# Differential attention: units 0 to 3 started further under the last value projection

**Profile.** The page is one execution under the profiler, slowest core; times in us unless marked ns, Lnnn a source line. Parts: engine busy times, 40 slices in busy tenths (PEclk is TensorE's granted clock), DMA queues, the critical chain, the costliest instruction groups (busy, mean ns, idle before and its releaser), DMA issues.

```text
span 659.1 us, 10778 instructions
## 1 busy us (share of the span) xinstructions
PE 632.2 (96%) x3614; PEld 527.6 (80%) x3614; DVE 535.7 (81%) x987; ACT 417.0 (63%) x815; POOL 24.1 (4%) x70
## 2 busy tenths in 40 slices
PE   8999989999999999999999999979999999999995
PEld 7998656678878888888887888757878888888894
DVE  4588598957899888888888547796889888888897
ACT  6554377827676666666667464664866666666665
POOL 2100000000000000000003000060000000000000
PEclk9999999999999999999999999999999999999998
DMA  8766020126355555555525545206446555555531
GB/s 285 272 241 223 9 119 2 66 87 266 142 198 204 190 193 191 191 190 190 187 71 191 193 157 176 115 2 223 163 164 218 195 184 188 191 190 187 188 116 65
DMA packets 21441, 109.12 MB, mean 166 GB/s; under 512 B 2592, under 2 KB 2976, under 8 KB 12448
## 3 DMA queue, kind: packets, MB, share of 16 engines
q1 hardware_dynamic: 21120, 108.48, 45.5%
q10 hardware_dynamic: 288, 0.22, 0.1%
HBM read 107.64 MB, written 1.05 MB: 165 GB/s over the span
## 4 chain that ended last, share of the span: by engine, by line
PE 74%; DVE 16%; ACT 3%; issue 2%; DMA 2%; POOL 2%; SPq 0%; DVEq 0%; ACTq 0%; POOLq 0%
PE psU L586 18%; PE psA L419 12%; PE psA L420 11%; PE psA L421 11%; PE psU L591 9%; DVE win_lo L1588 2%; DMA stage_out<-in_w_ffn_out 2%; DVE arena L1616 2%; DVE stat L1863 2%; DVE win_lo L1499 2%; DVE arena L1892 1%; PE psU L430 1%; PE psU L800 1%; PE psU L785 1%; DVE wout_lo L1606 1%
## 5 line engine op out<-in xcount | busy, mean ns | idle before, releaser
L586 PE MATMUL psU<-hA,win_hi 128*128 128x512 f32 x608 | 190.8, 395 | 0.0
L591 PEld LDWEIGHTS psU<-hA,win_lo 128*128 128x128 f32 x608 | 114.2, 188 | 26.6
L591 PE MATMUL psU<-hA,win_lo 128*128 128x256 f32 x608 | 119.4, 278 | 0.0
L1588 DVE TENSOR_TENSOR win_lo<-stage,win_hi 128x1024 fp32r<-128x1024 f32 x87 | 106.1, 1221 | 1.3 <-ACT win_hi L1143 1.3
L586 PEld LDWEIGHTS psU<-hA,win_hi 128*128 128x128 f32 x608 | 95.3, 189 | 2.8
L1143 ACT ACTIVATE win_hi<-stage 128x1024 fp32r<-128x1024 f32 x90 | 94.2, 1050 | 2.7 <-DMA stage<-in_w_ffn_in 2.6
L1499 DVE TENSOR_TENSOR win_lo<-stage,win_hi 128x1024 fp32r<-128x1024 f32 (+3 forms) x57 | 63.5, 1153 | 21.1 <-ACT win_hi L1075 20.9
L1616 DVE SCALAR_TENSOR_TENSOR arena<-arena,prm 128x255 f32<-128x255 f32 (+1 forms) x168 | 77.2, 481 | 3.7 <-ACT arena L1155 0.7
L419 PE MATMUL psA<-wout_hi,act_hi 128*128 128x512 f32 x176 | 69.5, 395 | 2.7 <-DVE act_lo L1655 2.5
L420 PE MATMUL psA<-wout_lo,act_hi 128*128 128x512 f32 x176 | 68.7, 390 | 0.0
L421 PE MATMUL psA<-wout_hi,act_lo 128*128 128x512 f32 x176 | 68.5, 389 | 0.0
(11 more groups left out here) (261 smaller groups left out, 1065.6 us busy)
## 6 DMA issues: line engine op xcount, KB each, us to landing
stage<-in_w_ffn_in SPq DMA_DIRECT2D x44, 1024.0 KB, 5.4
stage_out<-in_w_ffn_out SPq DMA_DIRECT2D x44, 516.0 KB, 3.5
stage<-in_w_kv SPq DMA_DIRECT2D x8, 1024.0 KB, 4.8
stage<-in_w_group SPq DMA_DIRECT2D x4, 1024.0 KB, 6.8
stage<-in_w_nsa_out SPq DMA_DIRECT2D x4, 1024.0 KB, 5.0
stage<-in_w_dq SPq DMA_DIRECT2D x4, 1024.0 KB, 4.8
stage<-in_w_dout SPq DMA_DIRECT2D x4, 1024.0 KB, 4.8
stage<-in_w_phi SPq DMA_DIRECT2D x2, 1024.0 KB, 4.8
```

The costliest lines, as they stand in the source:

```text
L586: mm(o, win_hi[:, slot, cs], hA[:, k, :, :].rearrange("p a q -> p (a q)"), start=k == 0, stop=False)
L591: last = mm(o[:, 0:S], win_lo[:, slot, cs], hA_hi[:, k2, :], start=False, stop=k2 == KT - 1)
L1588: last = dve.tensor_tensor(win_lo[:, slot, cs], stage[:, slot, cs], win_hi[:, slot, cs].bitcast(F32), sub)
```

**Starting point.**

| | before |
|---|---|
| time, median of 3 | 663.11 us |
| span of the profiled execution | 659.1 us |
| TensorE busy | 632.2 us (96%) |
| VectorE busy | 535.7 us (81%) |
| ScalarE busy | 417.0 us (63%) |
| GpSimd busy | 24.1 us (4%) |
| chain that ended last | PE 74%, DVE 16%, ACT 3% |

**Reference program.**

```python
kv = rmsnorm(x, kv_norm_g) @ kv_w            # keys (8 heads x 2 x 64), values (8 x 128)
q = (h @ w_q).reshape(B, S, DIFF_HEADS * 2, DIFF_QK_DIM)
...
s = jnp.einsum('bqhcd,bkhcd->bhcqk', qb, k) * scale
mask = kpos[None, :] <= t[:, None]
p = masked_softmax(s, mask[None, None, None])
a = p[:, :, 0] - lam * p[:, :, 1]
return jnp.einsum('bhqk,bkhd->bqhd', a.astype(v.dtype), v)
...
o = rmsnorm(o, subln_g) * (1.0 - lam_init)
return o.reshape(B, S, DIFF_V_W) @ w_out
```

**Modification.** The projection takes a table of functions to call after given k tiles. In the last value projection, scores of unit 2 come after k tile 1 (before: between the halves), the turns of units 0 and 1 between the halves, the products of unit 0 after k tile 5 and the scores of unit 3 after k tile 6 (all three before: behind the projection). Units 2 and 3 use the banks of `psA` that this projection leaves free, and later units alternate from there. VectorE and ScalarE take their parts of these units between the halves of the splits for chunks C_KV + 11 and C_DO. In VectorE's loop a turn was out_heads(u - 2), copy to `aT` of u, maxima of u + 3, mixing of u + 2; it becomes out_heads(u - 2), mixing of u + 1, copy of u, maxima of u + 2. ScalarE's loop keeps exponentials of u + 2 ahead of the squares of u - 2.

```diff
--- before.py
+++ after.py
@@ -103,6 +103,11 @@
 
 C_EARLY = 8
 PHI_PIECES = {3: (0,), 4: (1,), 5: (2,), 7: (3,), 9: (4, 5), 10: (6,), 11: (7,)}
+
+
+def pair_of(u):
+
+    return 0 if u == 2 else (u + 1) % 2
 
 
 def loads_of(n):
@@ -432,7 +437,7 @@
                     if t == TT - 1 and k % 2 == 1:
                         last.then_inc(sem["xT_bank"], 1)
 
-            def project(s0, h_hi, h_lo, out, width, k_tiles, h_waits=None, between=None, early=None):
+            def project(s0, h_hi, h_lo, out, width, k_tiles, h_waits=None, between=None, after={}):
 
                 for half in range(2):
                     if s0 == C_KV:
@@ -460,8 +465,8 @@
                         for t in range(TT):
                             last = three(out[t], h_hi[:, kk, t * P:(t + 1) * P], h_lo[:, kk, t * P:(t + 1) * P],
                                          wh[:, k, :], wl[:, k, :], kk == 0, kk == 2 * k_tiles - 1)
-                        if kk == 1 and early is not None:
-                            early()
+                        if kk in after:
+                            after[kk]()
                     last.then_inc(sem["in_used"], 1)
                     if half == 0 and between is not None:
                         between()
@@ -711,7 +716,7 @@
                     pe_.wait_ge(sem["proj_act"], g - 1)
                     pe_.wait_ge(sem["proj_dve"], g - 1)
                 project(2 * g, hA_hi, hA_lo, [psA[:, 2 * (g % 2) + t, 0:width] for t in range(TT)], width, 4,
-                        0 if g == 0 else None, (lambda: q_transposes(range(4, 8))) if g == 5 else None, x_rest if g == 0 else None)
+                        0 if g == 0 else None, (lambda: q_transposes(range(4, 8))) if g == 5 else None, {1: x_rest} if g == 0 else {})
                 if g == 1:
 
                     pe_.wait_ge(sem["proj_act"], 1)
@@ -936,16 +941,17 @@
                 hp, t = u // TT, u % TT
                 nk = (t + 1) * P
 
-                banks = psU[:, u, :, :] if u < 2 else psA[:, 2 * (u % 2):2 * (u % 2) + 2, :]
-                if u == 0:
+                banks = psU[:, u, :, :] if u < 2 else psA[:, 2 * pair_of(u):2 * pair_of(u) + 2, :]
+                if u < 2:
                     pe_.wait_ge(sem["dq_act"], 2)
                     pe_.wait_ge(sem["dq_dve"], 2)
-                if 2 <= u < 4:
-                    pe_.wait_ge(sem["proj_act"], NG + 3 + u)
-                    pe_.wait_ge(sem["proj_dve"], NG + 3 + u)
-                if u >= 4:
-                    pe_.wait_ge(sem["dnegmax"], u - 1)
-                    pe_.wait_ge(sem["dprobs"], 4 * (u - 1))
+                elif u in (2, 4):
+                    pe_.wait_ge(sem["proj_act"], NG + 4 + u // 2)
+                    pe_.wait_ge(sem["proj_dve"], NG + 4 + u // 2)
+                else:
+                    last_user = 2 if u == 3 else u - 2
+                    pe_.wait_ge(sem["dnegmax"], last_user + 1)
+                    pe_.wait_ge(sem["dprobs"], 4 * (last_user + 1))
                 for e in range(2):
                     h = 2 * hp + e
                     for c in range(2):
@@ -956,20 +962,6 @@
                     bank = banks[:, c, :].rearrange("p (e k) -> p e k", e=2)
                     last = mm(bank[:, :, t * P:nk], identb[:, :], cmask2, start=False, stop=True)
                 last.then_inc(sem["dscores"], 1)
-
-            for g in range(6):
-                if g >= 2 and g != 5:
-                    pe_.wait_ge(sem["proj_act"], NG + g - 1)
-                    pe_.wait_ge(sem["proj_dve"], NG + g - 1)
-                if g == 5:
-
-                    diff_scores(0)
-                    diff_scores(1)
-                    pe_.wait_ge(sem["proj_act"], NG + 4)
-                    pe_.wait_ge(sem["proj_dve"], NG + 4)
-                hh, hl = (hB_hi, hB_lo) if g in (2, 3) else (hA_hi, hA_lo)
-                project(C_KV + 2 * g, hh, hl, [psA[:, 2 * (g % 2) + t, :] for t in range(TT)], 512, 4,
-                        {0: 2 * KT, 2: 3 * KT}.get(g), {3: dk_transposes, 4: dq_transposes, 5: lambda: diff_scores(2)}.get(g))
 
             def diff_transpose(u):
 
@@ -994,11 +986,27 @@
                                   start=b == 0, stop=b == t)
                 last.then_inc(sem["do_bank"], 1)
 
+            def first_transposes():
+
+                diff_transpose(0)
+                diff_transpose(1)
+
+            for g in range(6):
+                if g >= 2 and g != 5:
+                    pe_.wait_ge(sem["proj_act"], NG + g - 1)
+                    pe_.wait_ge(sem["proj_dve"], NG + g - 1)
+                if g == 5:
+
+                    diff_scores(0)
+                    diff_scores(1)
+                    pe_.wait_ge(sem["proj_act"], NG + 4)
+                    pe_.wait_ge(sem["proj_dve"], NG + 4)
+                hh, hl = (hB_hi, hB_lo) if g in (2, 3) else (hA_hi, hA_lo)
+                project(C_KV + 2 * g, hh, hl, [psA[:, 2 * (g % 2) + t, :] for t in range(TT)], 512, 4,
+                        {0: 2 * KT, 2: 3 * KT}.get(g), {3: dk_transposes, 4: dq_transposes, 5: first_transposes}.get(g),
+                        {1: lambda: diff_scores(2), 5: lambda: diff_pv(0), 6: lambda: diff_scores(3)} if g == 5 else {})
+
             ND = DH // 2 * TT
-            diff_transpose(0)
-            diff_transpose(1)
-            diff_scores(3)
-            diff_pv(0)
             for u in range(2, ND):
                 if u + 2 < ND:
                     diff_scores(u + 2)
@@ -1391,6 +1399,10 @@
             ffn(0, C_F0, 1)
 
 
+            def diff_banks(u):
+
+                return psA[:, 2 * pair_of(u):2 * pair_of(u) + 2, :]
+
             h_hi(hA_hi, O_KG, 2)
             norm(2, x_new(2))
             h_hi(hB_hi, O_AG + KT, 2, 2 * KT, range(KT // 2))
@@ -1425,11 +1437,16 @@
                     for i in range(0, 4, 2):
                         act.wait_ge(sem["dq_bank"], i + 1)
                         act.activation(qrT[:, 2 * i:2 * i + 2, :].rearrange("p m q -> p (m q)"), free_banks[i], ACT.Copy, scale=SCALE).then_inc(sem["dq_act"], 1)
+                if c == 9:
+                    split(C_KV + 11, (0,))
+                    exps(0, 0, "d", free_diff, psU[:, 0, :, :])
+                    split(C_KV + 11, (1,))
+                    exps(1, 1, "d", free_diff, psU[:, 1, :, :])
                 if c == 10:
-
-                    for u in range(2):
-                        exps(u, u, "d", free_diff, psU[:, u, :, :])
-                if c < 11 and c != 1:
+                    exps(2, 0, "d", free_diff, diff_banks(2))
+                    split(C_DO)
+                    exps(3, 1, "d", free_diff, diff_banks(3))
+                if c < 9 and c != 1:
                     split(C_KV + c + 2)
                 if c == 0:
                     h_hi(hB_hi, O_AG + KT, 2, 2 * KT, range(KT // 2, KT))
@@ -1444,13 +1461,12 @@
                     act.wait_ge(sem["do_ready"], 2 * u + e + 1)
                     act.activation(arena[:, 3072 + (2 * u + e) * P:3072 + (2 * u + e + 1) * P], o_tok[:, t, h, :], ACT.Square,
                                    accum_out=sq_sub[:, t * DH + h:t * DH + h + 1]).then_inc(sem["do_sq"], 1)
-            for u in range(ND):
+            for u in range(2, ND):
                 if u + 2 < ND:
-                    exps(u + 2, u % TT, "d", free_diff)
-                if u >= 2:
-                    head_squares(u - 2)
-                if u in (1, 3):
-                    split(C_DO + 1, (u // 2,))
+                    exps(u + 2, u % TT, "d", free_diff, diff_banks(u + 2))
+                head_squares(u - 2)
+                if u in (3, 5):
+                    split(C_DO + 1, (u // 2 - 1,))
             def heads_hi(b):
 
                 act.wait_ge(sem["oT2_bank"], b + 1)
@@ -1992,6 +2008,24 @@
                     p0 = probs[:, u % 2, 0, e, 0:nk]
                     dve.scalar_tensor_tensor(p0, probs[:, u % 2, 1, e, 0:nk], fac[:, u, e:e + 1], p0, ALU.mult, ALU.add).then_inc(sem["dmixed"], 1)
 
+            def out_heads(u):
+
+                hp, t = u // TT, u % TT
+                dve.wait_ge(sem["do_bank"], u + 1)
+                dve.tensor_copy(o_tok[:, t, 2 * hp:2 * hp + 2, :].rearrange("p h d -> p (h d)"), psO[:, u % 2, 0:2 * DV]).then_inc(sem["do_ready"], 2)
+
+            def copy_aT(u):
+
+                nb = u % TT + 1
+                dve.wait_ge(sem["dT_bank"], u + 1)
+                if u >= 2:
+                    dve.wait_ge(sem["do_bank"], u - 1)
+                dve.tensor_copy(aT[:, u % 2, :, 0:nb, :], psT[:, u % 2, :].rearrange("p (e b q) -> p e b q", e=2, b=2)[:, :, 0:nb, :]).then_inc(sem["dT_ready"], 1)
+
+            def diff_banks(u):
+
+                return psA[:, 2 * pair_of(u):2 * pair_of(u) + 2, :]
+
             for c in range(12):
                 g = c // 2
                 if c == 1:
@@ -2011,7 +2045,7 @@
                     for i in range(1, 4, 2):
                         dve.wait_ge(sem["dk_bank"], i + 1)
```

(41 more changed lines are left out.)

**Effect.** The kernel now needs 0.66% more time.

The changed kernel took 667.12 us (median of 8 runs, 665.47 to 667.72) against 662.83 us before (8 runs on the same chip): a ratio of 1.0066, 95% interval 1.0046 to 1.0086.

The account below looks back on a forecast made before the run. VectorE was taken to set the pace; 6.4 us for units 4 to 7 and about 2 for drains, less moved work and slack, made about 6, plus up to 1 for GpSimd: 669.0 us forecast, range 666.2 to 671.2.

Parts of the forecast that it names:

- The named rival: VectorE's loop: exponentials overlap with its other work after all, the moved work shows, 661.6 us; chance of faster 0.06.
- The pace of the loop: VectorE's loop: maxima, exponentials, mixing and copies follow one another, 8.9 to 9.1 us for a pair against 5.8.
- the count of the steps: Loop over units 4 to 7: the slower pace is charged for two pairs of units, costing 6.4 us.
- the terms ahead of unit 4: Before the loop's unit 4: its scores wait for both drains of the last projection, about 2 us.
- the moved work and slack: Ahead of unit 4: 1 to 2 us of moved work, and slack, set against the added costs.
- the 6 of the sum: End of the attention loop: the first turn of the heads comes about 6 us later than before.
- the worth of the moved work: Under the last value projection: VectorE's loop sheds about 2.8 us, by work alone worth 1 to 2 us.
- GpSimd's part: GpSimd's norm of the second pair of heads, behind unit 3's squares, may add up to 1 us.

**Why the prediction was right on the time, and where its sum was not.**

**The main cause.** The loop handles the attention in units, each a pair of heads by 128 queries. For each unit VectorE finds the maxima of the scores, ScalarE makes the exponentials, and VectorE mixes them. The change put each unit's mixing right behind its own maxima, with one copy of 0.41 us between, so in the loop VectorE waits for ScalarE's exponentials of that same unit: four waits, 5.8 us in all, none before. Three of them, 4.12 us, lie between the maxima of unit 4 and those of unit 7, a stretch that takes 12.56 us in place of 8.51. The clearest price is read between two kernels that both have the moved work and differ in this order alone, with the last copies of the value projection (its drains) put first in both: 668.22 us with the new order, 662.49 with the order put back (the kernel before took 662.44 and 662.33 us beside them). The new order alone, put into the kernel before, also made VectorE wait for exponentials (9.2 us) and took 672.94 us. But that loop works one unit further ahead, and TensorE's products there wait 11.1 us for late copies against 0.2 us in the changed kernel, so its loss of 10.6 us is no measure of the change.

**A second cause lies under the first.** In the changed kernel the last drains of the value projection stand behind unit 3's exponentials on ScalarE and a half split on VectorE, and hold the scores of unit 4 for 2.48 us. With the order alone put back the kernel still took 666.10 us, with the drains alone put first 668.22, with both 662.49, which the runs do not tell from the time of before. Either one is enough to keep most of the loss: with the new order, mixing of unit 3 fills VectorE's time during the wait for the drains; with the old order that slot is an idle 2.25 us.

**The direction and the time.** Slower, 669.0 us with 666.2 to 671.2, was forecast; 667.12 was measured. The named rival, that the exponentials overlap with other work and the kernel takes 661.6 us, did not come about.

**The pace of the loop** was read nearly rightly: 8.9 to 9.1 us for a pair of units forecast, 8.66 measured from the maxima of unit 4 to those of unit 6 (5.79 before). The waits of single units, 1.2 us for narrow and 1.67 for wide ones, are what remains of exponentials of 1.5 and 1.9 us.

**What failed: the count of the steps.** The prediction charged two whole pairs, 6.4 us. The loop gained only three slower steps, units 4 to 5, 5 to 6 and 6 to 7, together 4.05 us. From the maxima of unit 7 to the first turn of the heads took 6.28 us before and 6.29 after. Unit 7's own row of maxima and exponentials, then its mixing, sets the time in both: from the maxima to the reciprocal that opens the mixing it took 3.22 us before and 3.20 after. A fourth step was charged that was serial in either order.

**What failed: the terms ahead of unit 4.** About 2 us were added because the scores of unit 4 wait for the drains, and the moved work and slack were taken off again, so that 6.4 became about 6. But the maxima of unit 4 came 1.51 us later, not a little sooner. TensorE did wait 2.48 us; of that, VectorE felt 0.52 us, ahead of the copy of unit 2. For the rest it had work of its own: a half split, its drain, and unit 3's mixing. With the drains put first in the new order the maxima of unit 4 came no sooner (21.08 against 21.02 us after the first scores), since unit 3's exponentials then stand behind the drain. That the sum came near is luck in part: the loop cost 4.05 us and not 6.4, the part ahead of it 1.51 us and not about minus 0.4, and 4.05 and 1.51 make nearly all of the 5.57 us by which the first turn of the heads is late, near the 6 of the sum.

**What failed: the worth of the moved work.** 1 to 2 us were taken as its gain, and 661.6 us as the time if it showed. With order and drains both undone and all the moved work in place, the kernel took 662.49 us, no faster than before. The last matmul of the projection starts 16.5 us after the first scores in place of 14.0, the maxima of unit 4 come at 19.47 us in place of 19.51, and the first turn of the heads comes 1.36 us later than before (its profiled execution spans 660.3 us, that of before 659.1). Of that, 1.16 us lie between the maxima of units 4 and 7, and VectorE waits 1.03 us there for TensorE's turns, with the clock at 1.00: each unit's mixing stands one turn of the loop ahead of its copy, and stood two ahead before. That this makes the waits is read from the order of the instructions; no run changed it alone. From there to the first turn of the heads, with the granted clock down to 0.63, it takes 6.52 us in place of 6.28.

**GpSimd's part** was put at up to 1 us more and cost nothing: before, TensorE waited 0.46 us for its norm of the second pair of heads; in the changed kernel it did not wait. Of the 5.57 us, 5.39 are left at that turn, and 4.6 in the spans of the two profiled executions; the medians lie 4.3 apart. What takes off the last part was not followed.

**What to carry to other kernels.**

In a loop over several engines, look at what stands between a result and its use on the engine that sets the pace. Maxima of the next unit ahead of the mixing of this one keep both engines busy; with the same work and the drains first in both, the other order took 12.57 us over three steps in place of 9.67, and 668.22 us in all in place of 662.49. Count too how many turns lie between a result and its use: with one turn fewer between mixing and copy, 1.03 us of waits came up here that the kernel before did not have. When work is moved ahead of a drain that frees banks, the drain waits behind it. And when undoing one suspect changes little, undo both before acquitting it.

**What the runs showed of the hardware.**

TensorE's clock fell behind some of its waits. It was granted 1.00 through the loop before and 0.87, 0.84 and 0.73 in three stretches after, between the levels of 1.2 and 2.4 GHz. Behind a wait of 2.03 us, eight score matmuls took 2.08 us in the changed kernel:

```profile
426.88 1.14 PE L959 MATMUL psA<-keysT,qrT 64*128 64x256 f32 x8
...
433.61 2.08 PE L959 MATMUL psA<-keysT,qrT 64*128 64x256 f32 x8 [2.03 <-ACT arena L1323]
```

They take 1.14 us at the full level. With short matmuls laid into the waits the clock stayed at 1.00. The length of the wait does not decide it alone: with the drains put first in the new order, the same scores behind a wait of 2.03 us took 1.13 us; and behind a wait of 2.48 us the clock stayed at 1.00 in the changed kernel and fell to 0.72 with the order put back. The Trainium skill, "TensorE: Matmul & The Clock Gate", section "HAM oscillation — how this bites in real kernels", describes a kernel whose clock is throttled again in the wait for a DMA between every two bursts of matmuls. The trace agrees in direction, though its waits are for other engines and not each of them was followed by a lower clock. Held at 1.00, the clock shortened the last four steps of the loop by 1.47 us (4.07 to 2.60) and brought the first turn of the heads 0.74 us sooner. The kernel's time did not move (667.29 against 667.12 us), as TensorE then waited 1.03 us for GpSimd.

Most of GpSimd's operations on 128x4 values took 0.20 us. With TensorE kept busy, two of them took 1.07 and 1.04 us while VectorE subtracted two 128x1024 tiles (2.35 us for both). The Trainium skill, "GPSIMD Engine Reference", section "8. Key points", says that the two engines share their SBUF interfaces and contend when VectorE has two SBUF inputs; the trace agrees: a subtraction of VectorE reads two tiles of SBUF, and the small operations beside it took five times as long.
